# Gates of two of three token tiles placed in DRAM by accumulating indirect DMAs instead of one-hot matmuls

## The edit

The grids of the first two dense tiles are no longer built. `gates` is laid out anew, cleared with zeros during the recurrence, and the gates of these tiles are added into it by 256 indirect DMAs from GpSimd, each of 128 elements of 4 bytes: one gate for each token. GpSimd issues them between the fetches of the rows of u. The third tile's grid is built in slots 42 to 118 and not stored. The choices of all four tiles, and the dot products of the fourth, are moved to other slots.

```diff
@@ gdn_recur (the new argument cleared_dram is handed down from the top)
+CLEAR = 1024
+        nothing, emptied, cleared = s.sb("nothing", [P, CLEAR]), s.sem("emptied"), s.sem("cleared")
+        spans = cleared_dram.rearrange("(p n) -> p n", p=P)
...
                 sp.dma_start(grow[:], norm_g.broadcast_to([P, P])).then_inc(load, 16)
+                sp.wait_ge(emptied, 1)
+                clears = spans.shape[1] // CLEAR
+                for i in range(clears):
+                    sp.dma_start(spans[:, i * CLEAR:(i + 1) * CLEAR], nothing[:]).then_inc(cleared, 16)
+                sp.wait_ge(cleared, 16 * clears)
 
             @block.gpsimd
             def _(pool):
+                nc.gpsimd.memset(nothing[:], 0.0).then_inc(emptied, 1)
                 pool.wait_ge(load, 16)
@@ class Picks
+    def place(self, dve, value, where, base):
+        v, picks = self.nc.vector, self.picks
+        self.link(v.scalar_tensor_tensor(picks[:, 1, :], picks[:, 1, :], float(NKEYS), picks[:, 2, :], ALU.mult, ALU.add))
+        self.link(v.tensor_scalar(picks[:, 2, :], picks[:, 1, :], float(KEPT * GRID), None, ALU.mult))
+        self.link(v.tensor_scalar(picks[:, 2, :], picks[:, 2, :], base, None, ALU.add))
+        self.link(v.tensor_copy(where, picks[:, 2, :]))
+        self.link(v.tensor_copy(value, picks[:, 0, :]))
@@ class Turns
+SCATTERED = 2
+STORED = KEPT - SCATTERED
...
-        if m % PIECE == 0:
-            sp.wait_ge(self.stored[m // PIECE], 16 * KEPT)
-        sp.dma_start(self.g[m % self.RING_G], self.gates[:, m:m + 1, :, :]).then_inc(self.load_g[m % self.RING_G], 16)
+        if STORED and m % PIECE == 0:
+            sp.wait_ge(self.stored[m // PIECE], 16 * STORED)
+        sp.dma_start(self.g[m % self.RING_G], self.gates[m]).then_inc(self.load_g[m % self.RING_G], 16)
@@ peer_front
-    GATES_FROM, GATES_OVER = (19, 57, 95), 21
-    CHOICES = ((1, 8), (8, 17), (40, 55), (78, 93))
+    CHOICES = ((1, 8), (8, 17), (17, 28), (28, 40))
+    GATES = ((42, 118),)
+    DOTS = [(10, 18, 5), (18, 28, 6), (28, 41, 9), (41, 126, 108)]
+    SCATTERS = (18, 126)
+    SCATTER_ORDER = [(0, 0), (0, 1)] + [pair for k in range(6) for pair in ((1, k), (0, k + 2))] + [(1, 6), (1, 7)]
...
-    batches = Spread([(a, a + GATES_OVER, BATCHES) for a in GATES_FROM])
-    store_from = [a + GATES_OVER for a in GATES_FROM[0:KEPT]]
-    dot_slots = Spread([(18, 40, 34), (42, 56, 4), (57, 78, 35), (80, 94, 4), (95, 116, 35), (116, 126, 16)])
+    batches = Spread([(a, b, BATCHES) for a, b in GATES])
+    store_from = [b for a, b in GATES[0:STORED]]
+    dot_slots = Spread(DOTS)
+    scatter_slots = Spread([SCATTERS + (TOPK * len(SCATTER_ORDER),)])
...
+        cells = gates.rearrange("n p g t -> (n p g t)").unsqueeze(1)
...
-                sp.wait_ge(spread, GRIDS * BATCHES)
+                sp.wait_ge(spread, len(GATES) * BATCHES)
+                for t in range(SCATTERED):
+                    sp.wait_ge(scattered[t], 16 * STEPS)
...
+                def scatter(k):
+                    t, head = SCATTER_ORDER[k // TOPK]
+                    i = head * TOPK + k % TOPK
+                    if k % TOPK == 0:
+                        pool.wait_ge(placed, t + 1)
+                        if head:
+                            pool.wait_ge(scattered[t], 16 * TOPK * head)
+                    nc.gpsimd.indirect_dma_start(cells, bass.IndirectOffsetOnAxis(ap=where[t][:, i:i + 1], axis=0), value[t][:, i:i + 1], None,
+                                                 compute_op=ALU.add).then_inc(scattered[t], 16)
+
                 pool.wait_ge(numbered, 1)
-                for i in range(STEPS):
-                    dots.fetch(pool, i)
+                for n in range(NKEYS):
+                    for i in dot_slots.inside(n + 1):
+                        dots.fetch(pool, i)
+                    for k in scatter_slots.inside(n):
+                        scatter(k)
...
+                    for t in range(SCATTERED):
+                        if n == CHOICES[t + 1][1]:
+                            pick.place(dve, value[t][:], where[t][:], base[:, t:t + 1])
+                            dve.sem_inc(placed, 1)
@@ yoco_trunk
-    gates = nc.dram_tensor("gates", [P, NKEYS, KEPT, GRID], F32).ap()
+    gates = nc.dram_tensor("gates", [NKEYS, P, KEPT, GRID], F32).ap()
```

More of the change, by code:

```diff
@@ L509, in rounds, with gdn_recur @@
         return i * (len(self.names) * self.heads) + 1
-def gdn_recur(nc, c, name, qkvT, gate, z, norm_g, o, square_sums):
+CLEAR = 1024
+def gdn_recur(nc, c, name, qkvT, gate, z, norm_g, o, square_sums, cleared_dram):
     G = 2
@@ L955, in _, with gdn_layer @@
                 norm.on_pool(pool)
-def gdn_layer(nc, c, h, w_in, conv_w, a_log, dt_bias, norm_g, w_out, ln_g, ln_b):
+def gdn_layer(nc, c, h, w_in, conv_w, a_log, dt_bias, norm_g, w_out, ln_g, ln_b, cleared_dram):
     with Stage(nc, "gdn") as s:
@@ L970, in gdn_layer @@
             gdn_normalize_gates(nc, c, "gdnn", qkvT, logits, a_log, dt_bias, gate)
-            gdn_recur(nc, c, "gdnr", qkvT, gate, z, norm_g, o, square_sums)
+            gdn_recur(nc, c, "gdnr", qkvT, gate, z, norm_g, o, square_sums, cleared_dram)
         project_out(nc, c, "gdnq", o, square_sums, w_out, h, ln_g, ln_b)
@@ L1988, in __init__ @@
         self.ge = cut(self.AHEAD * D, self.AHEAD, DENSE)
-        self.g = [ap.rearrange("p (a s n) -> p a s n", s=KEPT, a=1) for ap in cut(self.AHEAD * (D + DENSE), self.RING_G, KEPT * GRID)]
+        self.g = [ap.rearrange("p (s n) -> p s n", s=KEPT) for ap in cut(self.AHEAD * (D + DENSE), self.RING_G, KEPT * GRID)]
         self.load_v = [s.sem(f"load_v{i}") for i in range(self.RING_V)]
@@ L2029, in peer_front @@
     BATCHES = GRID // BATCH
-    GATES_FROM, GATES_OVER = (19, 57, 95), 21
-    CHOICES = ((1, 8), (8, 17), (40, 55), (78, 93))
+    CHOICES = ((1, 8), (8, 17), (17, 28), (28, 40))
[3 more added lines that the diff above has]
+    SCATTER_ORDER = [(0, 0), (0, 1)] + [pair for k in range(6) for pair in ((1, k), (0, k + 2))] + [(1, 6), (1, 7)]
     pieces = [Spread([(a, b, Picks.PIECES)]) for a, b in CHOICES]
     exp_after = [piece.at[6] + 1 for piece in pieces]
-    turn_after = [b for a, b in CHOICES[1:]]
-    batches = Spread([(a, a + GATES_OVER, BATCHES) for a in GATES_FROM])
-    store_from = [a + GATES_OVER for a in GATES_FROM[0:KEPT]]
-    dot_slots = Spread([(18, 40, 34), (42, 56, 4), (57, 78, 35), (80, 94, 4), (95, 116, 35), (116, 126, 16)])
+    turn_after = [b for a, b in CHOICES[1 + SCATTERED:]]
+    batches = Spread([(a, b, BATCHES) for a, b in GATES])
+    store_from = [b for a, b in GATES[0:STORED]]
+    dot_slots = Spread(DOTS)
+    scatter_slots = Spread([SCATTERS + (TOPK * len(SCATTER_ORDER),)])
     WEIGHTS_AT = (112, 126)
@@ L2050, in peer_front @@
         dots = DotRows(nc, s, u_tab, ids, x_last, hid_last)
-        giT, picks16 = s.sb("giT", [P, 2, DENSE]), s.sb("picks16", [P, DENSE], BF16)
+        SPREAD = (GRIDS - SCATTERED) * GRID
+        giT, picks16 = s.sb("giT", [P, 2, SPREAD]), s.sb("picks16", [P, SPREAD], BF16)
+        value = [s.sb(f"value{t}", [P, STEPS]) for t in range(SCATTERED)]
+        where = [s.sb(f"where{t}", [P, STEPS], U32) for t in range(SCATTERED)]
+        base_i, base = s.sb("base_i", [P, KEPT], I32), s.sb("base", [P, KEPT])
+        cells = gates.rearrange("n p g t -> (n p g t)").unsqueeze(1)
+        based, based16, placed = s.sem("based"), s.sem("base_copied"), s.sem("placed")
+        scattered = [s.sem(f"scattered{t}") for t in range(SCATTERED)]
         keys16 = s.sb("keys16", [P, NKEYS, BATCH], BF16)
@@ L2087, in _ @@
                     blocks.split_set_low(pool, n)
-                pool.wait_ge(numbered, 1)
-                for i in range(STEPS):
-                    dots.fetch(pool, i)
+                nc.gpsimd.iota(base_i[:], pattern=[[GRID, KEPT]], base=0, channel_multiplier=1).then_inc(based, 1)
+                def scatter(k):
[7 more added lines that the diff above has]
+                                                 compute_op=ALU.add).then_inc(scattered[t], 16)
+                pool.wait_ge(numbered, 1)
+                for n in range(NKEYS):
[3 more added lines that the diff above has]
+                        scatter(k)
             @block.tensor
@@ L2116, in _ @@
                         t = turn_after.index(n)
-                        pe.wait_ge(pick.picked, t + 2)
+                        pe.wait_ge(pick.picked, t + SCATTERED + 2)
                         if t:
@@ L2178, in store @@
                     at = slice(p * PIECE, (p + 1) * PIECE)
-                    act.dma_start(gates[:, at, g:g + 1, :], grid[:, at, :].unsqueeze(2)).then_inc(turns.stored[p], 16)
+                    act.dma_start(gates[at, :, SCATTERED + g, :].rearrange("n p t -> p n t"), grid[:, at, :]).then_inc(turns.stored[p], 16)
                 for n in range(NKEYS):
@@ L2198, in _ @@
                             fill(i)
-                    for g in range(KEPT):
+                    for g in range(STORED):
```

(9 more changed lines are left out.)

## The computation

```python
def peer(h, w_q, sub_keys, u_tab, v_tab):
    ...
        q = (xb @ w_q).reshape(tb, PEER_HEADS, 2, PEER_DHALF)
        sc = jnp.einsum('thpd,hpnd->thpn', q, sub_keys, preferred_element_type=jnp.float32)
        top_s, top_i = lax.top_k(sc, PEER_TOPK)
        cand_s = top_s[:, :, 0, :, None] + top_s[:, :, 1, None, :]
        cand_id = top_i[:, :, 0, :, None] * PEER_NKEYS + top_i[:, :, 1, None, :]
        best_s, best_j = lax.top_k(cand_s.reshape(tb, PEER_HEADS, PEER_TOPK * PEER_TOPK), PEER_TOPK)
        ids = jnp.take_along_axis(cand_id.reshape(tb, PEER_HEADS, PEER_TOPK * PEER_TOPK), best_j, -1)
        gate = jax.nn.softmax(best_s, -1).reshape(tb, PEER_HEADS * PEER_TOPK)
        ids = ids.reshape(tb, PEER_HEADS * PEER_TOPK)
        hid = jnp.einsum('td,ted->te', xb, u_tab[ids], preferred_element_type=jnp.float32)
        act = (gate * jax.nn.gelu(hid, approximate=False)).astype(xb.dtype)
        return jnp.einsum('te,ted->td', act, v_tab[ids])
```

## The kernel as it stood

| | |
|---|---|
| measured, median of 3 | 2377.48 us |
| profiled execution, its own time | 2367.82 us |
| its span (slowest core) | 2366.1 us |
| spans of the 8 cores | 2331.4 to 2366.1 us |
| TensorE / VectorE / ScalarE / GpSimd busy | 88% / 65% / 34% / 25% |
| granted TensorE clock, mean | 0.936 |
| moved by DMA | 482.35 MB, mean 204 GB/s |

### One profiled run, no edit

One profiled execution on the slowest core, in us unless ns is written; L12 is line 12 of the kernel. 1 busy time (PEld: TensorE's weight loads), 2 busy tenths in 40 slices (PEclk: granted clock), 3 DMA queues, 4 the chain that ended last, 5 costly groups with the idle time before them and its releaser, 6 DMA issues. The chain is left out here.

```text
span 2366.1 us, 29857 instructions; the slowest of 8 cores (2331.4 to 2366.1 us)
## 1 busy us (share of the span) xinstructions
PE 2072.5 (88%) x10899; PEld 1762.4 (74%) x10899; DVE 1546.9 (65%) x3344; ACT 815.3 (34%) x1473; POOL 592.6 (25%) x412
## 2 busy tenths in 40 slices
PE   6999688878898999999999969999999976986775
PEld 5877488878788999999999957777777764565332
DVE  3540755543589987688688548787787874436854
ACT  2223233332223564465366323333333332310000
POOL 2441100013320132133023334342233401002440
PEclk8999899989899999999999989999999997965898
DMA  4330000011424789989988999999999948047996
GB/s 126 89 89 19 2 1 1 1 53 38 116 80 139 245 289 283 287 282 297 292 280 290 294 283 314 321 312 323 321 312 326 324 146 273 6 125 274 335 334 233
DMA packets 227713, 482.35 MB, mean 204 GB/s; under 512 B 19152, under 2 KB 149680, under 8 KB 219120
## 3 DMA queue, kind: packets, MB, share of 16 engines
q1 hardware_dynamic: 129488, 235.57, 31.5%
q0 software_dynamic: 46224, 201.87, 26.1%
q10 hardware_dynamic: 51856, 43.00, 5.9%
HBM read 436.07 MB, written 44.30 MB: 203 GB/s over the span
## 5 line engine op out<-in xcount | busy, mean ns | idle before, releaser
L1921 PE MATMUL p0f_block_ps<-p0f_hTh,p0f_block_h 128*128 128x384 f32 (+1 forms) x1152 | 404.0, 351 | 28.9 <-DVE p0f_block_l L1910 11.6
L1921 PE MATMUL p0f_block_ps<-p0f_hTl,p0f_block_h 128*128 128x384 f32 (+1 forms) x1152 | 395.6, 343 | 0.0
L1921 PE MATMUL p0f_block_ps<-p0f_hTh,p0f_block_l 128*128 128x384 f32 (+1 forms) x1152 | 395.5, 343 | 0.0
L1965 POOL DMA_INDIRECT p0e_v_rows<-in_v_dram,p0h_ids x128 | 195.9, 1530 | 345.6 <-DVE trunk_h L1973 324.5
L1941 POOL DMA_INDIRECT p0f_u_rows<-in_u_dram,p0h_ids x128 | 155.1, 1212 | 502.9 <-DVE p0f_u_rows L1948 423.4
L2314 PE MATMUL p0e_ops<-p0e_vh,p0e_acth 128*128 128x512 f32 x768 | 242.1, 397 | 39.7 <-DVE p0e_actl L2344 39.4
L1921 PEld LDWEIGHTS p0f_block_ps<-p0f_hTh,p0f_block_h 128*128 128x128 f32 x1152 | 219.3, 190 | 39.9 <-issue 20.5
L2314 PE MATMUL p0e_ops<-p0e_vl,p0e_acth 128*128 128x512 f32 x768 | 238.9, 392 | 0.0
L2314 PE MATMUL p0e_ops<-p0e_vh,p0e_actl 128*128 128x512 f32 x768 | 238.3, 392 | 0.0
L1921 PEld LDWEIGHTS p0f_block_ps<-p0f_hTh,p0f_block_l 128*128 128x128 f32 x1152 | 218.6, 190 | 5.2
L1921 PEld LDWEIGHTS p0f_block_ps<-p0f_hTl,p0f_block_h 128*128 128x128 f32 x1152 | 218.9, 190 | 4.6
(11 more groups left out here) (506 smaller groups left out, 3778.8 us busy)
## 6 DMA issues: line engine op xcount, KB each, us to landing
p0f_block<-in_uT_dram SPq DMA_DIRECT2D x128, 512.0 KB
p0e_v<-in_v_dram SPq DMA_DIRECT2D x84, 512.0 KB
early<-p0f_gel ACTq DMA_DIRECT2D x128, 192.0 KB
p0h_spare<-in_v_dram SPq DMA_DIRECT2D x44, 512.0 KB
gdnp_raw<-in_a_w_in_dram SPq DMA_DIRECT2D x16, 1024.0 KB, 6.0
gates<-p0h_yard ACTq DMA_DIRECT2D x32, 512.0 KB, 8.5
p0h_spare<-gates SPq DMA_DIRECT2D x128, 128.0 KB
p0h_spare<-early SPq DMA_DIRECT2D x64, 192.0 KB
```

Source lines behind the costliest of these rows:

```text
L1921: last = self.nc.tensor.matmul(self.bank[r % 2][:, 0:cols], w[:, k, :], x[:, k, 0:cols], start=(k == 0 and m == 0), stop=(k == KC - 1 and ...
L1965: self.nc.gpsimd.indirect_dma_start(self.rows[i % self.RING][:], None, self.v_tab, bass.IndirectOffsetOnAxis(ap=self.ids[:, i:i + 1], axis ...
```

## Forecast, written ahead of the run

In the front TensorE was taken as the limit, with transfers deciding and binding at times: 2377 - 42 (batches gone) + 5 (crowded choices) + 12 (transfers) = 2352 us, range 2305 to 2430 us.

## On the chip

The kernel now needs 7.0% more time.

The changed kernel took 2548.28 us (median of 4, 2538.16 to 2598.95) against 2375.73 us for the kernel before: a ratio of 1.070, 95% interval 1.065 to 1.075. It is slower by 7%, outside the range that was forecast. In some executions one die shows a lower granted clock and they take longer (here 2598.95 us); medians include them, ratios do not, and without them the medians are 2541.8 us here, 2540.0 us in the run with another form of the low part, and 2324.6 us in the one with every second scatter. The profiled execution took 2541.8 us; its slowest core spans 2540.0 us, and all eight lie between 2503.0 and 2540.0 us.

A forecast was written before the change was run, and what follows sets the result against it.

The forecast's parts named there:

- the check of GpSimd's time: Front: at 1.2 us of a row fetch, 2.4 scatters and 1.3 fetches take 4.4 us of a slot: full, but fits.
- The transfers decide: Front slot: 4.1 us of transfers against about 4.8 us of TensorE; scatter packets bind at times, taking 12 us back.
- the way to a slower kernel: Front: 4-byte read-modify-writes at about 80 ns, 5.6 us of transfers a slot, 86 us more, near 2425 us; slower chance 0.27.
- 42 us off TensorE's path: Front: 63 grid slots cost about 63 us more for 96 batches; 64 batches go, 42 us off the critical path.
- the crowded choices: Front: all four choices now sit in slots 1 to 40, where VectorE has nearly no room; 5 us given back.
- the difference of two slots: Front: a grid slot lasts 5.5 us, one between grids 4.5 us; 63 grid slots cost about 63 us more.
- the clearing: Falls into the recurrence, whose DMA share is 0.01; no time was added for it.
- the expert stage: Stage behind the front, transfer-bound at 0.98: left as it is.

## Review

### Why the prediction was wrong

**Main cause.** The change hands GpSimd more issuing than the front has time for. An accumulating scatter of 128 elements occupies GpSimd for 1.81 us on average, and a gap of 0.27 us stands ahead of every issue. 256 scatters and the 121 fetches of u rows among them fill GpSimd from 809 to 1529 us without a pause (720 us by their rows). The fetches stand in the same in-order stream, so each comes late, and VectorE waits 357 us for rows of u. Behind that wait stand the one-hots of the third tile's grid, which cost TensorE 122 us, and the low part of a later block, which cost it 32 us. The expert stage starts 172 us later and is itself unchanged.

With the scatters left out the kernel took 2310.8 us, so they cost 237 us. In the 108 slots that hold them they cost 228 us (711 against 484, median of eight cores): 151 us of TensorE's idle time, and 76 us because the same matmuls ran at a lower granted clock (0.87 against 1.00). With every second scatter left out the kernel took 2328.2 us: a cost that goes with the transfers would have halved, but a full engine comes free at once. With all of them and a quarter of their elements it took 2491.5 us. The last two runs settle it between the issue and the transfers. A run with a GpSimd multiply in place of each scatter (2630.5 us) agrees, though it slowed VectorE too: GpSimd needed 7.5 us for a slot there, and a slot took 7.5 us.

**The step that failed: the check of GpSimd's time.** I wrote that 2.4 scatters and 1.3 fetches for a slot take 4.4 us and fit. I priced a scatter as a row fetch of 1.2 us, and left out the gap. With what was measured the sum is 2.4 x 2.08 + 1.1 x 1.50 = 6.6 us (the trace has 121 fetches in the 108 slots, 1.1 and not 1.3 for a slot), against 4.5 us of TensorE; the front ran at about 6.7 us (720 us for 108 slots). Two of the three missing pieces could be had before: the trace of the kernel before has 25 gaps of "issue" ahead of fetches, up to 0.3 us each and 7.6 us together (the other fetches had longer waits), and 4.4 us for a slot of 4.8 left no room for an error in an unknown instruction. The add was the third: the same scatter written without it was issued in 0.97 us at the least, with it in 1.56 us. The gap alone would have been enough to fail: with scatters that write, issued in 1.24 us, GpSimd was still full on four of the eight cores, which needed 582 to 586 us for these slots against 484 without scatters, and the kernel took 2475.5 us.

**"The transfers decide" was wrong as well.** I put the way to a slower kernel on packets of 4 bytes at 80 ns. The DMA share in the scatter stretch was 0.78 to 0.85 at about 200 GB/s; the engines had room, and the time did not follow the packets. The price itself, which no row of the kernel before showed, was near: the software queue took 50.9% of 16 engines' 200 us for 14,977 packets between 1000 and 1200 us, 1629 us. The trace's packet records divide it: 4,736 packets of rows took 211 ns on average, and the 8,578 packets of 4 bytes that lasted over 12 ns (67 scatters of 128) took 72 ns, with a median of 27 ns. So the packets were nearly as dear as I feared, and off the path.

**What the change removes: the right way, and too small.** 42 us off TensorE's path was the forecast for 64 batches of one-hot matmuls, 37 after 5 us were given back for the crowded choices. With the scatters out, the kernel was 60 us faster than the one before in the same job (2370.9 to 2310.8): the slot ran at 4.5 us, where I had counted 4.8 us. TensorE's busy time in the 108 slots fell by 64 us (544 to 480), 1.0 us for each batch. The row of the batches in the kernel before has that price, 88.8 us for 89 batches; I had taken 0.66 us from the difference of two slots, one of which TensorE did not fill (57.4 of 60 us). Forecast right were the clearing, which moved nothing (it was issued between 262 and 296 us, and the first block matmul of the front came at 608.6 us, before at 607.1), and the expert stage: 569 us before, 566 after.

**What stretches an issue is known in part.** Scatters were issued in 1.56 us at the least, but some took 2.2 or 2.6. These are the streams of both engines in the changed kernel, GpSimd first:

```profile
1103.43 1.58 POOL L2134 DMA_INDIRECT gates<-p0f_value,p0f_where  x1 [0.27 <-issue]
1105.28 2.19 POOL L2134 DMA_INDIRECT gates<-p0f_value,p0f_where  x1 [0.27 <-issue]
1107.75 2.60 POOL L2134 DMA_INDIRECT gates<-p0f_value,p0f_where  x1 [0.27 <-issue]
```

```profile
1103.67 1.23 DVE L1971 SCALAR_TENSOR_TENSOR p0f_u_rows<-p0f_u_rows,trunk_h 128x1024 f32<-128x1024 f32 x1 [1.81 <-DMA p0f_u_rows<-in_u_dram,p0h_ids]
...
1104.82 1.22 DVE L1933 TENSOR_TENSOR p0f_block_l<-p0f_block,p0f_block_h 128x1024 fp32r<-128x1024 f32 x1
1107.69 1.23 DVE L1971 SCALAR_TENSOR_TENSOR p0f_u_rows<-p0f_u_rows,trunk_h 128x1024 f32<-128x1024 f32 x1 [1.65 <-DMA p0f_u_rows<-in_u_dram,p0h_ids]
...
1108.85 0.42 DVE L2291 TENSOR_TENSOR p0f_hot<-p0f_keys,p0f_picks 128x512 bf16<-128x512 bf16 x1
1109.18 0.68 DVE L2293 TENSOR_TENSOR p0h_spare<-trunk_iota,p0f_giT 128x512 f32<-128x512 f32 x1
```

The first scatter has a dot beside it, and the low part for its last 0.2 us, and keeps its 1.58 us; the second has the low part, the third a dot and then the one-hots. I took the tensor_tensor form for the cause, exchanged it for scalar_tensor_tensor in the low part, and nothing moved (2548.6 us; 1771 ns for a scatter). The other idea was a full queue, and the trace speaks against it: on all eight cores, the 728 scatters that had no VectorE instruction beside them took 1.61 us at most, and with every second scatter left out, at a DMA share of 0.97 on core 7, 68 such scatters took 1.63 us at most. So a scatter is long only beside VectorE's work. On core 7 the 21 with the low part alone beside them averaged 2.18 us; the 42 with a dot alone had a median of 1.58 us, though the longest took 2.60. From 900 to 1500 us a scatter's length goes with its overlap with the low part (209 scatters: correlation 0.65, and 0.74 with the other form). Why one VectorE instruction does it and another mostly does not stays open.

The Trainium skill, page "SBUF — State Buffer", section "Who interferes with whom", says that a VectorE instruction with two inputs in SBUF contends with GpSimd instructions that read SBUF, and not with those that only write. The low part has two such inputs in either form, and the trace agrees that the form made no difference; but the dot has two as well, and a scatter beside a dot alone kept its 1.58 us in the median here.

### What to carry to other kernels

An engine that only issues transfers has a rate of its own: count its instructions for each slot, price each by its own kind with the gap between two, and compare the sum with the slot, before any count of bytes or packets. When the new instruction has no row in the old trace, a sum that fills 90% of the slot is not a fit. If fetches that the main path needs share an in-order stream with other work, the main path slows as soon as the stream is full, and hardly before: here 128 scatters cost 17 us, no more than executions of one kernel differ by, and 256 cost 237 us. TensorE then pays twice: for its pauses, and for a lower granted clock in the matmuls between them (76 of the 228 us here).

### What the runs showed of the hardware that was not expected

- The add is paid on GpSimd, at the issue: 1.56 us at the least with it and 0.97 us without, for the same 128 elements (mean 1.81 and 1.24 us).
- An issue costs mostly by the instruction: with 32 elements instead of 128 it still took 1.31 us at the least (mean 1.54 instead of 1.81).
- With no VectorE instruction beside it, an issue hardly varied: 1.56 to 1.61 us for 728 scatters of the changed kernel. All longer ones had one beside them.
- The row of such an instruction is not its transfer: the scatters landed 14.1 us after their issue in the median (2.2 to 29.2), while the fetches of u rows, issued between them, landed after 5.8 us (4.2 to 9.4). The Trainium skill, page "Perfetto Trace Analysis", section "DMA Instruction — SWDGE (GPSIMD)", states it so: the end that the profiler reports for such a DMA is that of the last descriptor's generation, not of the data. The trace agrees, with 1.8 us against 14.1 us.
- A GpSimd multiply of 128 x 768, repeated back to back, lengthened VectorE's dots from 1.22 to 2.12 us in the median (34 dots from 1000 to 1200 us).
- The granted clock of TensorE fell with its pauses: 1.00 in the front without scatters, where it was busy 120 of 120 us, and 0.86 in the changed one, where it was busy 44.9 of 60 us. In the 108 slots the same matmuls kept it busy for 480 and 556 us.
